# Layer 1 output projection: the first three tiles with k outermost, over eight PSUM banks

**Trace summary.** The page is one execution under the profiler, slowest core; times in us unless marked ns, Lnnn a source line. Parts: engine busy times, 40 slices in busy tenths (PEclk is TensorE's granted clock), DMA queues, the critical chain, the costliest instruction groups (busy, mean ns, idle before and its releaser), DMA issues.

```text
span 2072.9 us, 33689 instructions
## 1 busy us (share of the span) xinstructions
PE 1987.0 (96%) x12854; PEld 1750.9 (84%) x12854; DVE 1507.8 (73%) x2738; ACT 895.0 (43%) x1435; POOL 366.9 (18%) x354
## 2 busy tenths in 40 slices
PE   7999999989999999988999999999999998999998
PEld 6899999858999888646888878888888866999998
DVE  7759987696997689776687677575567886665554
ACT  5644444473445422575333342222215356644342
POOL 0003324002335400001100312202240001023223
PEclk9999999999999999999999999999999999999999
DMA  6345565505555432102344325354554311554552
GB/s 258 145 180 203 191 244 205 204 1 203 195 191 218 157 104 85 56 1 102 142 181 175 114 89 203 142 203 177 203 209 145 130 41 62 186 181 161 184 183 82
DMA packets 46990, 318.12 MB, mean 153 GB/s; under 512 B 5008, under 2 KB 8080, under 8 KB 9488
## 3 DMA queue, kind: packets, MB, share of 16 engines
q1 hardware_dynamic: 45568, 309.58, 41.1%
q0 software_dynamic: 1296, 6.82, 0.9%
HBM read 315.33 MB, written 1.05 MB: 153 GB/s over the span
## 4 chain that ended last, share of the span: by engine, by line
PE 85%; DVE 8%; ACT 5%; issue 1%; DMA 0%; POOL 0%; DVEq 0%; ACTq 0%; POOLq 0%
PE ps L665 83%; ACT arena L1197 4%; PE ps L914 2%; DVE arena L2030 2%; DVE w_lo L1607 1%; DVE small L1836 1%; DVE arena L1858 1%; ACT w_hi L1197 1%; DVE ps L1825 1%; ACT L1197 1%; DVE arena L1589 0%; DMA x<-x_in 0%; PE ps L1103 0%; PE ps L1096 0%; DVE rs L1787 0%
## 5 line engine op out<-in xcount | busy, mean ns | idle before, releaser
L665 PE MATMUL ps<-h_hi,w_hi 128*128 128x256 f32 (+2 forms) x2632 | 839.0, 319 | 21.4 <-DVE h_lo L1599 8.2
L665 PE MATMUL ps<-h_lo,w_hi 128*128 128x256 f32 (+2 forms) x2632 | 830.8, 316 | 0.0
L665 PE MATMUL ps<-h_hi,w_lo 128*128 128x256 f32 (+2 forms) x2632 | 830.6, 316 | 0.0
L1607 DVE TENSOR_TENSOR w_lo<-ring,w_hi 128x1024 fp32r<-128x1024 f32 x457 | 586.3, 1289 | 309.7 <-ACT w_hi L1197 308.8
L1197 ACT ACTIVATE w_hi<-ring 128x1024 fp32r<-128x1024 f32 x457 | 479.0, 1055 | 533.6 <-PE ps L665 486.5
L665 PEld LDWEIGHTS ps<-h_hi,w_hi 128*128 128x128 f32 (+1 forms) x2632 | 500.2, 190 | 60.5 <-issue 14.3
L665 PEld LDWEIGHTS ps<-h_hi,w_lo 128*128 128x128 f32 (+1 forms) x2632 | 501.6, 191 | 33.5
L665 PEld LDWEIGHTS ps<-h_lo,w_hi 128*128 128x128 f32 (+1 forms) x2632 | 500.7, 190 | 33.5
L1197 ACT ACTIVATE arena<-ps 128x512 f32<-128x512 f32 (+2 forms) x246 | 141.0, 579 | 343.8 <-PE ps L665 297.5
L665 PE MATMUL ps<-hid_hi,w_hi 128*128 128x256 f32 (+1 forms) x736 | 223.9, 304 | 0.0
L665 PE MATMUL ps<-hid_lo,w_hi 128*128 128x256 f32 (+1 forms) x736 | 223.9, 304 | 0.0
(11 more groups left out here) (193 smaller groups left out, 1951.2 us busy)
## 6 DMA issues: line engine op xcount, KB each, us to landing
ring<-wstream SPq DMA_DIRECT2D x290, 1024.0 KB, 4.8
arena<-c_in POOLq DMA_DIRECT2D x7, 512.0 KB, 4.6
arena<-rpb POOLq DMA_DIRECT2D x2, 1536.0 KB, 6.5
x<-x_in SPq DMA_DIRECT2D x2, 1024.0 KB, 12.2
out<-arena SPq DMA_DIRECT2D x8, 128.0 KB, 2.0
cst<-consts SPq DMA_DIRECT2D x1, 928.0 KB, 12.1
prm<-params SPq DMA_DIRECT2D x1, 580.0 KB, 10.7
ring<-wstream SPq DMA_DIRECT2D x1, 512.0 KB, 4.1
```

Of the source, the lines that this page charges most:

```text
L665: ins = nc.tensor.matmul(*a, **k)
L1607: V.tensor_tensor(w_lo[:, job % SPLITS, :], raw_job(job), w_hi[:, job % SPLITS, :].bitcast(F32), ALU.subtract).then_inc(weights_ready, 1)
```

**Timings so far.**

- median of three runs: 2075.39 us (2067.46 to 2075.89)
- span of the profiled execution: 2072.9 us
- TensorE busy: 1987.0 us, 96% of the span
- VectorE busy: 1507.8 us, 73%
- ScalarE busy: 895.0 us, 43%
- GpSimd busy: 366.9 us, 18%
- mean granted clock of TensorE: 0.982 of 2.4 GHz
- the stage `out1` on TensorE, first to last matmul: 1839.91 to 1868.81 us of the span

**Task.**

```python
def merge(br_a, br_b, br_c, gates, w_out):
    ga, gb, gc = jnp.split(gates, N_BRANCH, axis=-1)
    y = sigmoid(ga) * br_a + sigmoid(gb) * br_b + sigmoid(gc) * br_c
    return y @ w_out
...
x = x + g1 * merge(br_a, br_b, br_c, gates, w_out[l])
x = x + g2 * swiglu(modulate(rmsnorm_2(x, norm2_g[l]), sh2, sc2), w_ffn_in[l], w_ffn_out[l])
```

**Modification.** Layer 1's output projection gets its own loop on TensorE, `latents_out`. Tiles 0, 1 and 2 are made together: jobs 0, 1 and 2 and three banks are waited for first, then k runs outermost, with one wait for `h_ready` per k and nine matmuls behind it. Tiles 3 to 7 follow one by one with k innermost. Tile m of this stage lies in bank (m + 4) % 8, so each of the eight banks is used once, and `BANKS`, `out_bank` and `dual_residual` follow. Layer 0 keeps its loop.

```diff
-    BANKS += [(f"out{_l}", (2,) * 4), (f"mlp_in{_l}a", (HALF_A,) * 4), (f"mlp_out{_l}a", (2,) * 4),
+    BANKS += [(f"out{_l}", (1,) * 8 if _l else (2,) * 4), (f"mlp_in{_l}a", (HALF_A,) * 4), (f"mlp_out{_l}a", (2,) * 4),
...
 def out_bank(stage, m):
 
+    if stage == "out1":
+        return (m + 4) % 8, 0
     return ((m + 6) % 8, 0) if stage == "lru_out" else (m % 4, m // 4)
...
+            def latents_out(stage):
+
+                width = 3
+                ws = [job(stage, m) for m in range(width)]
+                for m in range(width):
+                    free(stage, *out_bank(stage, m))
+                for k in range(KD):
+                    pe.wait_ge(h_ready, hr.next())
+                    for m in range(width):
+                        b, _ = out_bank(stage, m)
+                        ins = product(acc[b][:, 0:S], ws[m](k), h_(k, 0, S), k == 0, k == KD - 1)
+                        if k == KD - 1:
+                            ins.then_inc(acc_full[b], 1)
+                            job_done()
+                for m in range(width, KD):
+                    b, n = out_bank(stage, m)
+                    w = job(stage, m)
+                    free(stage, b, n)
+                    for k in range(KD):
+                        ins = product(acc[b][:, 0:S], w(k), h_(k, 0, S), k == 0, k == KD - 1)
+                    ins.then_inc(acc_full[b], 1)
+                    job_done()
...
-                hidden_out(f"out{l}", KD, h_at[N], N, lambda k: pe.wait_ge(h_ready, hr.next()))
+                if l:
+                    latents_out("out1")
+                else:
+                    hidden_out("out0", KD, h_at[N], N, lambda k: pe.wait_ge(h_ready, hr.next()))
...
-                    full(stage, m % 4, m // 4)
+                    b, n = out_bank(stage, m)
+                    full(stage, b, n)
...
-                        ins = V.scalar_tensor_tensor(out=o, in0=acc[m % 4][:, s * S:(s + 1) * S], scalar=mods[:, l, gate + m, s:s + 1], in1=o,
+                        ins = V.scalar_tensor_tensor(out=o, in0=acc[b][:, s * S:(s + 1) * S], scalar=mods[:, l, gate + m, s:s + 1], in1=o,
...
-                    ins.then_inc(acc_free[m % 4], 1)
+                    ins.then_inc(acc_free[b], 1)
```

**Outcome.** New time over old: 1.0029, so close to no change.

The changed kernel took 2081.25 us in the median (20 runs, 2071.88 to 2088.97), the kernel before 2071.95 (20 runs, 2066.68 to 2086.82). The ratio is 1.0029, with a 95% interval from 1.0015 to 1.0043: slower by 6 us, 3 to 9. The two medians lie 9.3 us apart and the two means 6.5; I go by the ratio, since it has an interval. By the 0.5% of the prediction that is no change, on the side and of about the size that it forecast (+4 us, +0.2%). The span of the profiled execution is 2079.2 us, against 2072.9 before.

What follows compares the result with a forecast made beforehand. TensorE's chain was taken to bound the kernel, with weight jobs and GpSimd's last addition at this stage. TensorE's +1.7 us sits within GpSimd's 4.5 later, less up to 0.5: +4 on 2075.4 gives 2079.4 us, range 2070 to 2084.

Steps and rivals of the forecast that it cites:

- The start: TensorE's first matmul of layer 1's output projection waits for job 2's `w_lo`, some 5.6 us behind the branch.
- No wait inside, and none before tile 4: TensorE has no wait inside the 72 matmuls; tile 3 covers job 4's weights with a margin of 0.7 us.
- TensorE's end: Last matmul of the stage 1.7 us later, with 6.1 us at 1.2 GHz; +0.4 with 3.4 us low.
- GpSimd late next: GpSimd's sum of squares, held by six `w_lo` of VectorE, ends at about 1873.7, 4.5 us later.
- Behind the stage: Root, next stage's `h` tiles and their low-clock restart keep their length and shift by +4 us.
- The time itself: Whole kernel: 2075.4 + 4 = 2079.4 us, +0.2%; chance 0.66.
- The change does what it says: Rival: TensorE starts three tiles at 1839.91 with no low clock; gain about 5 us, 2070.5; chance 0.05.
- The clock returns early: Rival: GpSimd not held or clock back early, so only TensorE's shift of +0.4 to +1.7, 2076.5; chance 0.25.
- C: Rival theory of the experiments: loss lies outside the stage, in matmul spacing elsewhere, varying between runs; no chance given.

Runs made afterwards that it cites:

- second profile of before: The kernel before, unchanged, run and profiled again: 2076.43 us, ratio 0.9992.
- first pair: First profiles of the changed kernel and the kernel before, nothing else altered: medians 2081.25 and 2071.95 us, ratio 1.0029.
- banks only: Changed kernel with one tile in the group, so k is innermost for every tile and only the eight banks remain: 2076.06 us, ratio 0.9994.
- job 2 later: Kernel before with only job 2's `w_lo` moved behind the last two `h_lo` tiles on VectorE: 2071.35 us, ratio 0.9981.
- three versions that start with two tiles: Changed kernel with k outermost over two tiles, with two tiles staggered, and staggered with job 2's `w_lo` moved later: ratios 0.9987, 0.9962, 0.9983.
- second pair: Both kernels unchanged, run and profiled again: changed 2081.52 us, ratio 1.0028; before 2076.43 us, ratio 0.9992.
- two tiles wide: Changed kernel with two tiles instead of three in the k-outermost group: 2073.07 us, ratio 0.9987.
- two tiles, staggered: Changed kernel, but tile 0 takes k = 0 to 3, then tile 1, then both k = 4 to 7, others one by one: 2066.02 us, ratio 0.9962.

**Why the prediction was right, and where a term was off.**

**The start.** The forecast was a first matmul some 5.6 us behind the branch, held by the third weight job. It came 5.90 us behind the last matmul of the branch, with 5.63 us of idle time released by `w_lo`. The step from the end of that `w_lo` to the matmul was 0.20 us (1854.65 to 1854.85) and not 0.04. With two tiles the start followed job 1, so the cause is shown.

**No wait inside, and none before tile 4.** Right. Jobs 4, 5 and 6 were rounded back to back as forecast: the timeline of ScalarE in the changed kernel has them in one row, and the next job waits for TensorE as ever.

```profile
1864.23 2.96 ACT L1225 ACTIVATE w_hi<-ring 128x1024 fp32r<-128x1024 f32 x3 [7.68 <-PE ps L667]
1867.63 1.06 ACT L1225 ACTIVATE w_hi<-ring 128x1024 fp32r<-128x1024 f32 x1 [0.44 <-PE ps L667]
```

**TensorE's end: the term that was mis-sized.** The forecast was +1.7 us, with 6.1 us at 1.2 GHz behind the wait as in the profile of before; the other end, +0.4, had 3.4 us. Measured is 29.08 - 28.73 = +0.35. The windows of the changed kernel, to be read against the earlier trace rows:

```profile
1854.85:1857.76 2.91, 2.91 (x13) 2.91 (x14) 1.81 (x5) 1.06 (x1) 0.00 (x0) 0.50 0.22 90
1857.76:1878.00 20.24, 20.24 (x179) 20.24 (x179) 11.45 (x15) 8.33 (x8) 10.89 (x10) 1.00 0.49 172
```

The low stretch was 2.9 us, half of the row at the same place. The failed step is the choice between the ends of a range by the nearest row: that row was the longest that this place has shown. Five profiles with the old waits or the new one count 12, 12, 14, 15 and 18 low matmuls, and only the one read beforehand 27. Against the second profile of before (28.11) the same term is +1.0 to +1.2, so most of the miss of the first pair is that one row.

The Trainium skill, page "TensorE: Matmul & The Clock Gate", section "HAM oscillation — how this bites in real kernels", advises to do all k of one output tile before waiting for a DMA. The prediction read the trace of before as disagreeing with this; it doesn't show that, since tile 0 of the kernel before waits for `h` between its k, and so does not do what is advised. No run here tests the advice as it stands. What they show is that the loop order alone does not decide: 27, 15, 12 and 15 low matmuls with k innermost and waits for `h` inside (before twice, banks only, job 2 later), none in the three versions that start with two tiles, but 12, 14 and 18 with three tiles k outermost behind a wait of 5.6 us.

**GpSimd late next.** Right in kind and nearly in size. GpSimd and VectorE of the changed kernel, to be read against the earlier trace rows:

```profile
1864.63 0.61 POOL L563 TENSOR_TENSOR arena<-x 128x256 f32<-128x256 f32 x1 [95.16 <-DVE x L2017]
1867.09 1.46 POOL L563 TENSOR_TENSOR arena<-x 128x256 f32<-128x256 f32 x1 [1.85 <-DVE x L2017]
1868.63 1.60 POOL L567 TENSOR_TENSOR arena<-arena 128x256 f32<-128x256 f32 x1
1870.31 1.48 POOL L563 TENSOR_TENSOR arena<-x 128x256 f32<-128x256 f32 x1
...
1874.24 1.75 POOL L567 TENSOR_TENSOR arena<-arena 128x256 f32<-128x256 f32 x1
1876.07 0.61 POOL L563 TENSOR_TENSOR arena<-x 128x256 f32<-128x256 f32 x1
1876.76 0.74 POOL L567 TENSOR_TENSOR arena<-arena 128x256 f32<-128x256 f32 x1
1877.58 1.47 POOL L563 TENSOR_TENSOR arena<-x 128x256 f32<-128x256 f32 x1
...
1880.62 0.72 POOL L567 TENSOR_TENSOR arena<-arena 128x256 f32<-128x256 f32 x1
```

```profile
1865.33 1.23 DVE L1635 TENSOR_TENSOR w_lo<-ring,w_hi 128x1024 fp32r<-128x1024 f32 x1 [0.78 <-ACT w_hi L1225]
...
1866.87 1.21 DVE L1635 TENSOR_TENSOR w_lo<-ring,w_hi 128x1024 fp32r<-128x1024 f32 x1
...
1868.39 1.24 DVE L1635 TENSOR_TENSOR w_lo<-ring,w_hi 128x1024 fp32r<-128x1024 f32 x1
...
1876.89 1.69 DVE L1635 TENSOR_TENSOR w_lo<-ring,w_hi 128x1024 fp32r<-128x1024 f32 x1 [0.78 <-ACT w_hi L1225]
```

GpSimd has no idle time from tile 1 on. Of its 12 steps behind tile 1's `x`, six are short (0.61 to 0.74 us) and six long (1.46 to 1.75), as many as were walked through with six `w_lo`, though the last hold fell elsewhere. From tile 1's `x` to the last addition's end the forecast had 1873.75 - 1859.1 = 14.65 us; measured are 1881.34 - 1866.95 = 14.4. GpSimd's end slipped by 32.39 - 29.40 = 3.0 us and not 4.5; nearly all of the difference is TensorE's term above, on which this one was stacked. In the second pair it slipped by 32.63 - 28.69 = 3.9 us.

The Trainium skill, page "SBUF — State Buffer", section "Who interferes with whom", says that a VectorE operation with two inputs in SBUF and a GpSimd operation that reads SBUF exclude each other for a whole instruction. The rows agree, in both directions: the square begun at 1867.09 ends 0.47 us behind the `w_lo` that ends at 1868.08, and the `w_lo` begun at 1876.89, during an addition, took 1.69 us and not 1.23.

**Behind the stage.** The prediction let everything behind GpSimd shift with its length kept. In the first pair the length grew: the eight matmuls of the sum took 1.53 us against 1.18, the four of the spread 1.22 against 0.71, at granted clocks of 0.62 and 0.50 against 1.00. The root slipped by 3.3 us and the MLP by 3.85, so this added 0.9 us to GpSimd's 3.0. There the stage came close to the +4 forecast partly by errors that cancel. In the second pair the same matmuls took 1.30 against 1.29 and 1.22 against 1.22, nothing was added behind GpSimd, and the terms lie near the forecast one by one: +1.2 for TensorE's end and 3.33 - 0.58 = 2.75 for GpSimd behind it, forecast as 1.7 and 2.8. So the low clock behind the stage is not the change's own.

**The time itself.** That 2079.4 us lies so near the measured 2081.25 is in part luck. It was counted from a median of three runs, 2075.39, which over 20 runs is 2071.95; the forecast step of +4 us is what can be judged, and the interval of 3 to 9 us holds it.

**The rivals.** "The change does what it says" needed job 2 by 1840; no run had that. "The clock returns early" was right on the clock, but GpSimd was held all the same, so its time of +0.4 to +1.7 was not. C, the loss elsewhere, bears on the profiled spans, which differ by 6.3 us one way in the first pair and the other way in the second. It does not explain the ratio, which repeats at 1.0029 and 1.0028, nor the 3.85 and 3.96 us that the stage loses in both pairs.

**What to carry to other kernels.**

A loop with k outermost that asks for the weights of all its n tiles first cannot start before the n-th job is ready: compare the time at which the n-th job is ready with the last input tile that the loop was meant to cover, and take tiles into the group as their weights come. Then ask which engine consumes the tiles: tiles that finish together turn a consumer that just kept up into the end of the stage, above all a GpSimd chain beside two-input operations of VectorE. Where a term rests on how long the clock stays low, one profile's row is one draw; look for more rows before choosing an end of the range.

**What the runs showed that was not expected.**

At a granted clock of 1.00, matmuls of 256 columns are issued 0.113 or 0.118 us apart, with the same spacing for hundreds of them. Two windows of the kernel before (length, busy us and instructions of PE, granted clock, DMA share, GB/s), in two stages that the change does not touch:

```profile
160.00:340.00 180.00, 180.00 (x1589) 1.00 0.58 210
1910.00:2010.00 100.00, 100.00 (x852) 1.00 0.53 188
```

The same stretches of the program in the changed kernel:

```profile
160.00:340.00 180.00, 180.00 (x1530) 1.00 0.58 206
1910.00:2010.00 100.00, 100.00 (x885) 1.00 0.55 194
```

And in the second profile of the changed kernel, whose instructions are the same as in its first:

```profile
160.00:340.00 180.00, 180.00 (x1589) 1.00 0.58 210
1910.00:2010.00 100.00, 100.00 (x885) 1.00 0.55 198
```

That is 180 / 1589 = 0.113 and 100 / 852 = 0.117 us before, 0.118 and 0.113 after. By its first and last rows the first of these stages takes 192.9 us before and 200.9 after, 8 us of the 9.15 by which the changed execution reached `out1` late; the other takes 144.9 and 138.8, which gives 6 back. In the first stage the spacing thus differs between executions of the same instructions (1530 and 1589), and of the ten profiles only one has the wider. In the second stage both profiles of before have the wider (852 and 851) and the other eight the narrower (885), so there the profiles alone do not rule out that it goes with the program. The ratios speak against that: with 6 us gained there, on top of what the stage gained, and all else equal, banks only and two tiles wide would be at ratios near 0.997 and 0.995, below their intervals, which begin at 0.9974 and 0.9961.

In the ten profiled executions between some 410 and 2590 matmuls of 256 columns had the wider spacing, an estimated 1.9 to 11.7 us at 0.0045 each. That is about half of the spread between runs of one kernel (2066.68 to 2086.82 us before) and more than the effect of this change; no row shows what sets it, and it stays open. What was expected of the second profile of before did not come: the spacing was the wider one in the same one of the two stages as in the first, and its span was 6.3 us longer, though some 440 more matmuls at the wider spacing make 2.0. Its mean granted clock was lower as well, 0.979 against 0.982.

The clock is the second point, in one profile each: it stayed at 1.00 behind a single wait of 1.75 us (two tiles wide) and behind waits of 0.34 and 1.11 us (two tiles, staggered), and fell behind three groups of three matmuls with waits of 0.67, 0.51 and 0.51 us ahead of them (before, job 2 later).
